# Another set of tables for who makes each half of a weight tile, and at which place

**Trace summary.** The page is one execution under the profiler, slowest core; times in us unless marked ns, Lnnn a source line. Parts: engine busy times, 40 slices in busy tenths (PEclk is TensorE's granted clock), DMA queues, the critical chain, the costliest instruction groups (busy, mean ns, idle before and its releaser), DMA issues.

```text
span 294.6 us, 4506 instructions; the slowest of 8 cores (286.2 to 294.6 us)
## 1 busy us (share of the span) xinstructions
PE 271.1 (92%) x1323; PEld 181.2 (62%) x1323; DVE 204.1 (69%) x356; ACT 182.4 (62%) x265; POOL 110.5 (38%) x52
## 2 busy tenths in 40 slices
PE   5897959999999989999999999999999889999980
PEld 4674847688578868778655685556566456663320
DVE  0686467888865576566989975966899969765323
ACT  2641599635535597526478976478999796723313
POOL 1000050029914216997000009858109629900003
PEclk9998997999979999999999999999999999999997
DMA  6999960419840430099399999999999999999901
GB/s 110 330 334 287 365 230 8 145 49 376 246 187 0 142 123 20 13 321 344 138 309 297 341 350 329 267 398 316 328 341 287 396 314 321 351 337 339 366 20 36
DMA packets 11446, 72.29 MB, mean 245 GB/s; under 512 B 1557, under 2 KB 1813, under 8 KB 3231
## 3 DMA queue, kind: packets, MB, share of 16 engines
q1 hardware_dynamic: 10991, 71.86, 73.1%
q10 hardware_dynamic: 432, 0.15, 0.2%
HBM read 71.48 MB, written 0.26 MB: 243 GB/s over the span
## 4 chain that ended last, share of the span: by engine, by line
PE 47%; DVE 17%; DMA 13%; issue 9%; ACT 7%; SPq 3%; POOLq 1%; DVEq 1%; ACTq 0%; POOL 0%
PE ps L1323 8%; PE ps L1324 8%; PE ps L1328 8%; DMA x_own<-x_own 7%; PE ps L1552 7%; DMA w_slot<-w 6%; PE ps L1298 4%; PE ps L1300 4%; PE ps L1299 4%; DVE w_lo L518 3%; DVE cacc L1047 2%; PE ps L1335 2%; ACT ps L702 1%; ACT xt L651 1%; SPq L539 1%
## 5 line engine op out<-in xcount | busy, mean ns | idle before, releaser
L597 POOL TENSOR_TENSOR w_lo<-w_slot,w_hi 128x1024 fp32r<-128x1024 f32 x34 | 102.0, 3024 | 111.7 <-ACT w_hi L623 111.6
L623 ACT ACTIVATE w_hi<-w_slot 128x2048 fp32r<-128x2048 f32 x51 | 96.2, 1919 | 25.8 <-DMA w_slot<-w 14.9
L518 DVE TENSOR_TENSOR w_lo<-w_slot,w_hi 128x2048 fp32r<-128x2048 f32 x34 | 82.2, 2437 | 7.2 <-ACT w_hi L623 4.7
L1323 PE MATMUL ps<-w_hi,h_hi 128*66 128x512 f32 x136 | 53.9, 396 | 2.8 <-ACT u_sb L807 2.8
L1324 PE MATMUL ps<-w_lo,h_hi 128*66 128x512 f32 x136 | 53.5, 394 | 0.0
L1328 PE MATMUL ps<-w_hi,h_lo 128*66 128x512 f32 x136 | 37.0, 394 | 0.0
L1298 PE MATMUL ps<-hT_hi,w_hi 128*128 128x512 f32 x64 | 26.8, 419 | 2.1 <-DVE w_lo L518 2.0
L1323 PEld LDWEIGHTS ps<-w_hi,h_hi 128*66 128x66 f32 x136 | 18.6, 136 | 15.4 <-issue 4.2
L1246 DVE SCALAR_TENSOR_TENSOR cv<-ps,par,cv 128x64 f32<-128x64 f32 x88 | 18.9, 277 | 11.8 <-ACT cv L816 10.7
L1300 PE MATMUL ps<-hT_hi,w_lo 128*128 128x512 f32 x64 | 26.5, 414 | 0.0
L1299 PE MATMUL ps<-hT_lo,w_hi 128*128 128x512 f32 x64 | 26.3, 411 | 0.0
(11 more groups left out here) (259 smaller groups left out, 391.3 us busy)
## 6 DMA issues: line engine op xcount, KB each, us to landing
w_slot<-w SPq DMA_DIRECT2D x62, 1024.0 KB, 14.4
xt<-x_tok SPq DMA_DIRECT2D x1, 2048.0 KB, 19.4
x_win<-xT SPq DMA_DIRECT2D x4, 256.0 KB, 7.0
w_slot<-w SPq DMA_DIRECT2D x4, 256.0 KB, 7.3
x_win<-xT SPq DMA_DIRECT2D x1, 1024.0 KB, 9.5
x_own<-x_own SPq DMA_DIRECT2D x1, 264.0 KB
x<-x_own SPq DMA_DIRECT2D x1, 264.0 KB
gF<-g_final SPq DMA_DIRECT2D x1, 256.0 KB, 12.9
```

The costliest lines, as they stand in the source:

```text
L518: eng.tensor_tensor(lo(n), raw(n), hi(n).bitcast(F32), ALU.subtract).then_inc(done, 1)
L597: ins = pool.tensor_tensor(lo(n)[:, cols], raw(n)[:, cols], hi(n)[:, cols].bitcast(F32), ALU.subtract)
L623: act.activation(hi(n), raw(n), ACT.Copy).then_inc(hi_ready, 1)
L1323: pe.matmul(dst, hi(k), wh[:, k, :], start=first and k == 0, stop=False)
```

**Starting point.**

| what | before |
|---|---|
| runs | 308.06, 295.35 and 305.27 us, median 305.27 us |
| profiled execution | 296.18 us, span of its slowest core 294.6 us |
| spans of the 8 cores | 286.2 to 294.6 us |
| TensorE busy | 271.1 us (92%) |
| VectorE, ScalarE, GpSimd busy | 204.1, 182.4, 110.5 us |
| read from HBM | 71.48 MB, 243 GB/s over the span |

**Reference program.**

```
h = rms_norm(x, norm_mix_g)
q_a, k_a, v_a, q_m, k_m, v_m, o_m, i_m, f_m, g_a, g_m = split(h @ w_in)
y_attn  = moba_attention(rope(q_a), rope(k_a), v_a) @ w_branch_attn
y_mlstm = (rms_norm(mlstm(silu(conv(q_m, k_m)), v_m, i_m, f_m)) * sigmoid(o_m)) @ w_branch_mlstm
x = x + (sigmoid(g_a) * y_attn + sigmoid(g_m) * y_mlstm) @ w_out
gate, up = split(causal_dwconv(rms_norm(x, norm_ffn_g) @ w_up, conv_ffn))
x = x + (silu(gate) * up) @ w_down
return rms_norm(x, norm_final_g)
```

**Patch.** The three tables get other entries; nothing else changes. Which tile is loaded when, and the list of items, stay. GpSimd makes 17 lower halves before and after. Tiles 9, 26, 40, 48 and 50 go from GpSimd to VectorE, and tiles 14, 30, 41, 45 and 51 from VectorE to GpSimd. In UPPER_AT 10 of 48 places rise and 26 fall, most by 1 to 5; tile 12 falls from 40 to 27.

```diff
-BY_POOL = [7, 8, 9, 10, 11, 12, 13, 15, 16, 26, 28, 31, 33, 40, 44, 48, 50]
+BY_POOL = [7, 8, 10, 11, 12, 13, 14, 15, 16, 28, 30, 31, 33, 41, 44, 45, 51]
 BY_VECTOR = [n for n in range(SPLIT) if n not in BY_POOL]
 
 
-UPPER_AT = [7, 11, 17, 17, 18, 20, 26, 35, 40, 40, 40, 44, 44, 44, 50, 50, 56, 59, 64, 64, 70, 70, 84, 88, 88,
-            92, 93, 93, 94, 96, 96, 100, 101, 101, 102, 102, 103, 105, 105, 105, 110, 110, 110, 115, 117, 121,
-            121, 130]
-LOWER_AT = [12, 14, 17, 27, 31, 36, 36, 36, 42, 43, 45, 51, 54, 54, 57, 60, 67, 67, 70, 76, 81, 90, 93, 93, 94,
-            96, 97, 99, 101, 104, 104, 104, 105, 107, 107, 107, 107, 111, 111, 116, 120, 120, 120, 123, 126,
-            127, 135, 136]
+UPPER_AT = [11, 11, 16, 17, 19, 19, 22, 26, 27, 38, 42, 42, 42, 43, 50, 50, 52, 56, 61, 64, 70, 70, 85, 86, 86,
+            88, 88, 91, 93, 93, 94, 96, 101, 102, 102, 102, 103, 104, 105, 106, 109, 111, 114, 116, 118, 119,
+            119, 123]
+LOWER_AT = [15, 15, 20, 23, 26, 27, 30, 34, 36, 40, 43, 51, 51, 55, 55, 59, 64, 64, 73, 76, 83, 89, 91, 92, 93,
+            96, 101, 101, 101, 101, 104, 104, 105, 105, 105, 107, 107, 108, 108, 112, 114, 114, 122, 122, 122,
+            122, 125, 128]
```

**Outcome.** Run time went up by 0.88%.

The changed kernel is slower: it takes 1.0088 times as long as the kernel before, 95% interval [1.0052, 1.0123], which is 2.6 us on 295 us. Over 14 runs of each, the medians are 300.25 us (296.93 to 323.77) and 296.96 us (294.17 to 308.06). In some executions of either kernel the cores of one die, or of both, show a lower granted clock and take some per cent longer, so all ratios here are formed from the other executions, and the profiled execution of the changed kernel, in which cores 2 to 5 had 0.88 to 0.91, is read on cores 0, 1, 6 and 7, mostly on core 7 (292.2 us before, 294.6 us after).

The account below looks back on a forecast made before the run. The prediction took TensorE to bound the kernel and summed 295.35 us (fastest run before) - 2.5 for the removed wait + 1 for new waits = 293.9 us; likeliest 294.0 us, range 289.5 to 305.5 us.

Parts of the forecast that it names:

- TensorE bounds the kernel: Whole kernel: TensorE nine tenths busy or more in most slices from 80 us; tables only win back or add short idle times.
- The win: At 216 to 240 us: tiles 45 and 46 go behind ScalarE's u_sb copy, removing 2.5 us of TensorE idle time.
- The charge: Short new waits, from tiles 34, 50, 51 asked for earlier and tile 51 moving to GpSimd: 1 us added.
- The way named as the strongest to the other side: ScalarE stands at tiles 34 and 50 before copies TensorE needs, 3.1 us each, nothing won back: 295.4 + 6.2 = 301.6 us.
- The tile on GpSimd: Tile 51 moves to GpSimd, where a half takes 2 x 3.0 = 6.0 us instead of 2.4 on VectorE.

Follow-up runs that it names:

- the late tables alone: The kernel before with the new table entries for tiles 35 to 51 alone, from about 200 us on; measured ratio to the kernel before 0.9962 [0.9921, 1.0003].

**Why the prediction was wrong.**

**TensorE bounds the kernel, so a table can only win or make short waits.** Right as far as the traces go: TensorE has the same 1323 matmuls in both, and the stretches in which it lost or won most are those in which a wait, or the lower clock behind one, came or went.

**The win: ScalarE no longer makes three upper halves ahead of a copy (u_sb) that TensorE needs at 235 us, worth 2.5 us.** Right in kind, too large in size. The 2.5 us were read on one core, the slowest; of the others one waited 2.6 us there, one 1.3 us and five 0.7 us. In the mean the changed kernel gained 1.6 us in that stretch, and the kernel before with only the new entries for tiles 35 to 51 took 0.9962 times its time [0.9921, 1.0003], 1.1 us less, which is not clear of noise.

**The charge: 1 us for short new waits.** This is the step that failed. It was a guess, and none of the entries outside that one stretch had been followed to the item at which they fall. The kernel is slower because of two new waits of TensorE, one of 3.1 us and one of 0.8 to 3.1 us depending on the core. Together with the lower clock behind them their two stretches cost 7.7 us in the mean where 1 was charged, and with both undone the ratio went from 1.0088 to 0.9933:

- *The main cause, the larger loss on the mean core, is a lower half put in the middle of an item.* The lower half of tile 4 went from place 12 to 15 (and that of tile 5 from 14 to 15). Place 15 lies on VectorE inside the item that computes the gate rows, behind a wait of 1.57 us for a product of TensorE and four small operations. TensorE comes from that same product to the projection QM, of which tile 4 is the second half, and waits 3.1 us for it. Together with the lower clock the stretch took 30.4 us instead of 25.2. With the two entries put back alone, it took 25.1 us, and the mean span of a core fell by 2.9 us over repeated runs; the ratio fell only to 1.0058, as the slowest core stood further above the mean. From 48 to 60 us the mean granted clock was 0.72 on one core, 0.86 on two and 1.00 on the fourth that was read; with the wait gone it was 1.00 (2.4 GHz) on all eight. The Trainium skill, "TensorE: Matmul & The Clock Gate", section "What's actually happening", says that the throttled clock is the default and that activity releases it. The traces agree in so far as every low clock there came behind idle time of TensorE: behind this wait on three of the four cores, and on one core of the kernel with both repairs (0.91), which had been idle for 2 us shortly before. But such a wait does not always bring it: one core waited 3.05 us and stayed at 1.00.
- *The second is GpSimd at work when VectorE needs to be quick.* Tile 30 was given to GpSimd, which then worked without a pause from 180 to 204 us. VectorE's lower half of tile 32, ahead of the operation that makes the second half of the feed-forward's input (h_hi), took 4.3 to 6.6 us in its company instead of 2.3, and TensorE waited 0.8 to 3.1 us for h_hi. With tile 30 given back to VectorE alone, VectorE met GpSimd between two operations on seven of eight cores, tile 32 took 2.4 or 2.5 us, the wait was gone there, the mean span fell by 2.3 us and the ratio to 1.0017. The Trainium skill, "SBUF — State Buffer", section "SBUF: two separate sides", says that VectorE with two SBUF inputs and GpSimd hold one pair of ports by turns, and that "the other fully blocks"; the trace agrees (on one core tile 32 took 6.58 us, of which 2.29 are its own and the other 4.3 about the rest of one operation of GpSimd, 2.1 us, and all of the next, 2.4 us).

Of the first loss 2.1 us came back by itself: while TensorE is late, a later wait for osig, the mLSTM's output gate (0.6 to 3.5 us before), does not occur. The two losses and the two gains make +3.9 us in the mean, with -1.0 us elsewhere, against 2.6 us (1.0088) measured on the slowest core. With both repaired, three entries for lower halves and tile 30's engine, the kernel is faster than the one before, 0.9933 [0.9888, 0.9978]. The forecast of -0.5% has the wrong sign for the tables as they are. That it comes near the -0.7% of the repaired ones is partly luck: the repaired kernel gained 1.6 us in the stretch that was priced at 2.5, and some 0.9 us in stretches that the forecast did not look at.

**The way named as the strongest to the other side: ScalarE standing at tiles 34 and 50 until they land, 6.2 us.** Not what made the kernel slower, though a little of it is there. For tile 34 ScalarE did wait 1.4 to 1.7 us on three of the four cores read, but the h_hi behind it came only 0.25 us later than before (197.13 against 196.88 us on one core), and with tile 34 left as it was and tile 30 moved the wait for h_hi was gone on seven cores of eight; on the eighth 0.45 us of it stood behind 2.07 us for tile 34. For tile 50 ScalarE waited 1.25 us on one core, and TensorE 1.3 us for a u_sb later on that core, where the others waited 0.3 us at most. So what the traces show of this way is at most 1.3 us on single cores, not 6.2 us, and no experiment separated it.

**The tile on GpSimd, 6.0 us instead of 2.4 on VectorE.** Tile 51 took 7.0 us there on one core, and TensorE did not wait for it (a tile takes 4.8 us on GpSimd when VectorE is not in its way). The price that mattered is what GpSimd does to VectorE's operations meanwhile, which was not in the sum.

**What to carry to other kernels.**

When a schedule is a table of places, resolve every moved entry to the instruction before it and the consumer behind it, and not only those in the stretch with the visible wait: the entry that costs is one that slid behind a wait for the same engine that needs its result. Read a wait on all the cores before it is priced; 2.5 us on the slowest one was 0.7 us on five others. Work given to GpSimd is not free for VectorE when both read two operands from SBUF, so keep it away from the one VectorE operation that TensorE is about to need.

**What the runs showed of the hardware.**

When a lower half on VectorE and one on GpSimd, which works in two back-to-back operations of 2.4 us, come to run together, small differences in their start decide much. In the kernel before, VectorE began tile 32 some 0.06 us ahead of GpSimd and took 2.29 us, while GpSimd's first operation took 4.50 us. With GpSimd ahead by 0.08 to 0.17 us, in one and the same execution (the one with the lower halves of tiles 4 and 5 put back), VectorE went behind one of GpSimd's two operations on four cores (4.4 to 4.5 us) and behind both on the other four (6.8 us). The lead alone does not sort them: it was 0.10 to 0.13 us on the four cores with 6.8 us, and 0.08, 0.14, 0.16 and 0.17 us on the others. What decides it is open. So TensorE waits 0.8 us for its input on some cores and 3.2 on others, in one program. The slowest core there, core 3, was one of the latter, and it also had one of the long waits for osig.

The last product (DN) waited for the transfers of its tiles on single cores: 2.1 us in all on one core with the late tables alone, and 2.3 us on one core with tile 30 put back. On both of these cores ScalarE, too, had waited for tiles 49 and 50 to land, about 0.8 to 1.4 us each. With both repairs, the fastest of these kernels, no core shows such a wait, so a quicker TensorE is not enough to bring it; its cause is open.
